# Fourteen projections of a two-block layer: 512-column products whose halves are added on eviction

### What does this kernel compute?

```python
n = rmsnorm(h, g_mix[l])
proj = n @ w_in[l]
(b_gate, c_gate, h_conv, q, k_c, v_c, k_s, v_s, k_w, v_w, g_br, g_conv, g_attn) = split(proj)
u = c_gate * h_conv                              # short_conv_mixer
up = jnp.pad(u, ((0, 0), (CONV_WIDTH - 1, 0), (0, 0)))
conv = sum(up[:, k:k + S, :] * conv_w[k] for k in range(CONV_WIDTH))
y_conv = (b_gate * conv) @ w_conv_out
# ... attention with k_w, then the gated mix, the FFN, and the second block
```

### What does the change do?

The two products of the later keys and the twelve of the convolution branch go from `stationary` (24 matmuls of 256 columns, both parts of the activations accumulated into one half of a bank) to `both` (8 matmuls of 512 columns, which leave the two parts in the two halves, and 8 of 256). ScalarE copies the second half of the bank to SBUF (`low_part`), and VectorE adds the first half to it (`summed`) before what it did with the bank earlier. Two evictions of keys and four of the gate that ScalarE did alone before are now done by the two engines together.

```diff
 # ScalarE
+            def low_part(done, count, c, slot):
+                e.wait_ge(done, count)
+                e.activation(SGC[:, slot, :], B[c][:, S:2 * S], ACT.Copy).then_inc(low_act, 1)
 ...
-                    keys(1, c)
+                    low_part(keys_pe, 3 + c, c, 6 + c)
 ...
-                        e.wait_ge(cg_pe, 2 * i + c + 1)
-                        if i == 1:
-                            e.wait_ge(conv_lo, c + 1)
-                        e.activation(CG[:, c, :], B[c][:, 0:S], ACT.Copy).then_inc(cg_sb, 1)
+                        low_part(cg_pe, 2 * i + c + 1, c, c)
                         yield
                     hi(u + 3)
-                    yield
-                    yield
+                    for c in range(2):
+                        low_part(up_pe, 2 * i + c + 1, c, 2 + c)
+                        yield
                     hi(u + 4)
-                    yield
-                    convolved(2 * i)
-                    yield
+                    for c in range(2):
+                        low_part(bg_pe, 2 * i + c + 1, c, 4 + c)
+                        if c == 1:
+                            convolved(2 * i)
+                        yield
 # VectorE
+            def summed(c, slot, count, dst):
+                e.wait_ge(low_act, count)
+                return e.tensor_tensor(dst, B[c][:, 0:S], SGC[:, slot, :], ALU.add)
 ...
+                    summed(c, 6 + c, c + 1, KT[:, 1, c, :]).then_inc(keys_sb, 1)
 ...
+                        if i == 1:
+                            e.wait_ge(conv_lo, c + 1)
+                        summed(c, c, 6 * i + c + 3, CG[:, c, :]).then_inc(cg_sb, 1)
 ...
-                        e.wait_ge(up_pe, n + 1)
+                        own.step(summed(c, 2 + c, 6 * i + c + 5, SGC[:, 2 + c, :]))
                         e.wait_ge(cg_sb, n + 1)
 ...
-                        e.tensor_tensor(UP[:, c, 2:258], B[c][:, 0:S], CG[:, c, :], ALU.mult).then_inc(up_sb, 1)
+                        own.wait()
+                        e.tensor_tensor(UP[:, c, 2:258], SGC[:, 2 + c, :], CG[:, c, :], ALU.mult).then_inc(up_sb, 1)
 ...
+                        own.step(summed(c, 4 + c, 6 * i + c + 7, SGC[:, 4 + c, :]))
                         own.wait()
-                        e.wait_ge(bg_pe, n + 1)
-                        e.tensor_tensor(CG[:, c, :], B[c][:, 0:S], CG[:, c, :], ALU.mult).then_inc(bg_sb, 1)
+                        e.tensor_tensor(CG[:, c, :], SGC[:, 4 + c, :], CG[:, c, :], ALU.mult).then_inc(bg_sb, 1)
 # TensorE, the same for cg, up and bg
-                    keys(U_FILL, 1, c)
+                    take(c, keys_sb, c + 3)
+                    both(U_FILL, 128 * c, B[c], 0, c == 0).then_inc(keys_pe, 1)
 ...
-                        stationary(u, 128 * c, B[c][:, 0:S], 0, c == 0).then_inc(cg_pe, 1)
+                        both(u, 128 * c, B[c], 0, c == 0).then_inc(cg_pe, 1)
```

### What does the profiler show before the change?

The page is one execution under the profiler, slowest core; times in us unless marked ns, Lnnn a source line. Parts: engine busy times, 40 slices in busy tenths (PEclk is TensorE's granted clock), DMA queues, the critical chain, the costliest instruction groups (busy, mean ns, idle before and its releaser), DMA issues.

```text
span 744.1 us, 11570 instructions
## 1 busy us (share of the span) xinstructions
PE 739.4 (99%) x4557; PEld 640.3 (86%) x4557; DVE 517.9 (70%) x834; ACT 415.9 (56%) x788; POOL 66.5 (9%) x103
## 2 busy tenths in 40 slices
PE   9999999999999999999999999999999999999998
PEld 8999989877788888888888888887888888888886
DVE  5784777795756677887367757898667777447762
ACT  6475557456454456565356547697646656346640
POOL 7300000000010000530000004400100000000000
PEclk9999999999999999999999999999999999999999
DMA  8998454343355546656655562735355655656511
GB/s 261 296 316 270 94 116 147 113 151 114 133 170 197 182 150 219 201 211 227 190 174 203 170 226 60 253 117 179 109 166 170 195 200 175 221 169 193 203 57 56
DMA packets 99209, 131.26 MB, mean 176 GB/s; under 512 B 5357, under 2 KB 79163, under 8 KB 99156
## 3 DMA queue, kind: packets, MB, share of 16 engines
q1 hardware_dynamic: 96564, 125.58, 52.5%
q0 software_dynamic: 2304, 4.43, 2.7%
q10 hardware_dynamic: 288, 0.52, 0.2%
HBM read 128.68 MB, written 1.84 MB: 175 GB/s over the span
## 4 chain that ended last, share of the span: by engine, by line
PE 97%; DVE 2%; ACT 1%; issue 0%; POOL 0%; POOLq 0%
PE B L1631 39%; PE B L1597 22%; PE B L1602 11%; PE B L1586 11%; PE B L1812 2%; PE B L1859 2%; PE B L1822 2%; PE B L1644 1%; PE B L1695 1%; DVE LO L1007 1%; PE B L1638 1%; PE B L1815 1%; PE B L1839 1%; PE B L1740 1%; PE B L1798 0%; PE B L1739 0%
## 5 line engine op out<-in xcount | busy, mean ns | idle before, releaser
L1007 DVE TENSOR_TENSOR LO<-RAW,HI 128x1024 fp32r<-128x1024 f32 x236 | 282.4, 1235 | 100.7 <-ACT HI L543 100.2
L1631 PE MATMUL B<-HI,AA 128*128 128x512 f32 (+1 forms) x960 | 286.4, 376 | 0.3 <-DVE AA L1013 0.2
L543 ACT ACTIVATE HI<-RAW 128x1024 fp32r<-128x1024 f32 (+1 forms) x240 | 236.9, 1038 | 61.4 <-PE B L1631 57.8
L1631 PEld LDWEIGHTS B<-HI,AA 128*128 128x128 f32 x960 | 175.7, 188 | 33.0 <-issue 1.1
L1597 PE MATMUL B<-AA,HI 128*128 128x512 f32 x704 | 179.2, 393 | 0.0
L1631 PE MATMUL B<-LO,AA 128*128 128x512 f32 (+1 forms) x480 | 178.5, 372 | 0.0
L1597 PEld LDWEIGHTS B<-AA,HI 128*128 128x128 f32 x704 | 126.7, 189 | 23.0 <-issue 0.7
L1631 PEld LDWEIGHTS B<-LO,AA 128*128 128x128 f32 x480 | 90.6, 189 | 14.7
L1602 PEld LDWEIGHTS B<-AA,LO 128*128 128x128 f32 x704 | 96.6, 190 | 7.1
L1602 PE MATMUL B<-AA,LO 128*128 128x256 f32 x704 | 98.8, 282 | 0.0
L1586 PE MATMUL B<-AA,HI 128*128 128x256 f32 x448 | 83.1, 286 | 0.0
(11 more groups left out here) (313 smaller groups left out, 634.1 us busy)
## 6 DMA issues: line engine op xcount, KB each, us to landing
RAW<-in_w_in SPq DMA_DIRECT2D x29, 1024.0 KB, 5.5
RAW<-in_w_gate SPq DMA_DIRECT2D x22, 1024.0 KB, 5.4
RAW<-in_w_up SPq DMA_DIRECT2D x22, 1024.0 KB, 5.4
RAW<-in_w_down SPq DMA_DIRECT2D x22, 1024.0 KB, 5.0
RAW<-in_w_in SPq DMA_DIRECT2D x10, 512.0 KB, 6.3
RAW<-in_w_attn_out SPq DMA_DIRECT2D x4, 1024.0 KB, 5.1
RAW<-in_w_o SPq DMA_DIRECT2D x4, 1024.0 KB, 5.0
RAW<-in_w_out SPq DMA_DIRECT2D x4, 1024.0 KB, 5.0
```

The costliest lines, as they stand in the source:

```text
L543: e.activation(pieces(HI, NSPL, i, k), pieces(RAW, NRAW, i, k), ACT.Copy).then_inc(split_hi, 1)
L1007: e.tensor_tensor(pieces(LO, NSPL, i, k), pieces(RAW, NRAW, i, k), pieces(HI, NSPL, i, k), ALU.subtract).then_inc(split_lo, 1)
L1631: x = e.matmul(dst, a, w[:, t, c0:c0 + n], start=(first and t == 0 and k == 0), stop=(last and t == nk - 1 and k == 2))
```

### What were the times without the change?

| | |
|---|---|
| three runs | 745.41 us median (744.83 to 745.76) |
| profiled execution | 745.85 us, its span 744.1 us, granted clock 1.00 |
| busy share | PE 99%, DVE 70%, ACT 56% |
| 132 to 141 us | DVE busy 8.69 of 9 us, ACT 4.62 |
| L792, ACT copy of a bank's second half in the FFN | 372 ns |
| L1329, DVE sum of both halves in the FFN | 418 ns |
| ACT split of a 1 MB unit (L543 x2) at 138.38 us | 2.00 us |

### What happened to the run time?

Run time stayed within half a per cent, up by 0.38%.

The changed kernel takes 748.20 us (median of 7 runs, 747.06 to 750.40) against 745.76 us for the kernel before (7 runs, 744.83 to 745.92): a ratio of 1.0038, 95% interval 1.0028 to 1.0047. It is slower, by about 2.4 us at the median. The profiled execution is the longest of the seven, 750.40 us, with a span of 748.3 us.

The account below looks back on a forecast made before the run. TensorE was taken to bound the stretch from 84 to 142 us, while banks and weights are ready on time. The forecast was 745.4 + 1.6 (late gates) = 747.0 us, range 744.1 to 748.4.

Parts of the forecast that it names:

- two places with little slack: Banks for the second product of the pair at 116.49 us and the gates at 141.18: 0.34 and 0.49 us of slack.
- nothing later gives the time back: After the late gates, TensorE is busy to the end, so their delay of about 1.6 us stays.
- The saving of the products: Fourteen products on TensorE, each 2.79 us in place of 2.88, save about 1.2 us.
- The slacks: Bank 1 freed at 119.03 us for a start near 119.37, bank 0 at 140.69 for 141.18: 0.34 and 0.49 us.
- The second release: Bank 0, needed by the gates: two more sums and the delayed copy free it near 142.8 us, gates about 1.6 late.
- The first place: Second half of the pair at 116.49 us: bank 1 released 0.9 us later, TensorE about 0.55 us behind its old time.
- The sum: Whole kernel: 745.4 us plus 1.6 us for the late start of the gates gives 747.0 us.
- The strongest way to the other side: Softmax and split work ahead of both evictions follows TensorE's earlier finish; releases stay within slack, saving stands, 744.2 us.

### Why was the prediction right about the direction and short of the size?

**The main cause.** The change is slower because eight of the fourteen added sums on VectorE, with the copies ahead of them, free two PSUM banks too late, and TensorE, which had no wait in this stretch before, stands still at both. In the changed kernel it waits 1.05 us before a convolution product at 120.13 us and 1.78 us before the gates at 143.58 us. With only VectorE's sums for the up and b_gate products left out, copies kept, the kernel took 745.76 us against 745.89 for the kernel before: the whole loss was gone. With all sums kept, but ScalarE's copy put ahead of the weight split that it stands behind, it took 747.01 us and waited 0.99 and 1.36 us: the copy's place adds to the loss, but does not make it alone.

**Where it would happen was right.** The prediction named two places with little slack (the time between the release of a bank and the product that needs it): the second of the two convolution products that start at 116.49 us, and the first gate at 141.18 us. These are the only two waits of TensorE in the stretch. It also said that nothing later gives the time back: from the gates to the end of the span are 603.1 us before and 603.1 to 603.2 us in every experiment.

**The saving of the products was a little too large, and mattered less than it seemed.** It was put at 0.09 us a product, 1.2 us in all (14 x 0.09 is 1.26). Measured over seven products it is 0.07 us, 0.98 us in all. The Trainium skill, "TensorE: Matmul & The Clock Gate", section "Back-to-back issue gap", puts the gap of an isolated matmul of N columns at N/2.4 + 2.5 ns on the fast clock, and says that in a stream of weight loads and matmuls both set the spacing; an estimate by the isolated gap is 2.5 ns for a pair of 256 columns made one of 512, and 0.28 us for the 112 pairs. The trace, which is such a stream, does not agree with that estimate: 0.07 us over the eight pairs of a product is 9 ns a pair, and the measurement decides. With the new products and the old evictions, which leaves the low part's share out, the kernel took 745.35 us against 745.89 (ratio 0.9994, interval 0.9985 to 1.0003): about half of the saving at the median, though the interval holds all of it as well as none. With the old products and the new evictions it took 747.91 us, against 748.20 for the changed kernel, so beside late banks the saving of the products did not show: time saved ahead of a late bank becomes a longer wait for it.

**The slacks were read too large.** The prediction compared the end of VectorE's release with the start of a piece of the chain, and had 0.34 and 0.49 us. The timeline of TensorE in the kernel before has both products earlier:

```profile
119.21 0.40 PE L1586 MATMUL B<-AA,HI 128*128 128x256 f32 x2
...
141.01 0.40 PE L1631 MATMUL B<-HI,AA 128*128 128x512 f32 x1
```

The first is the product that the prediction has at 119.37 us, the second is the first gate. So the slacks were 119.21 - 119.03 = 0.18 us and 141.01 - 140.69 = 0.32 us.

**The second release was sized 0.4 us short.** This is the step that failed: "two more sums and the copy behind a delayed split free the bank near 142.8" us, 2.1 us later than before, for the bank that the gates need. Times are counted here from the first score matmul ahead of all changed products (73.12 us before, 73.48 in the changed kernel). So counted, the bank came free 2.48 us later (143.53 - 73.48 = 70.05 us, against 140.69 - 73.12 = 67.57). The parts are in VectorE's timeline, first before, then changed:

```profile
125.56 1.29 DVE L1140 TENSOR_REDUCE SM<-B 128x2 f32<-128x512 f32 x2 [3.43 <-PE B L1815]
```

```profile
126.51 1.29 DVE L1145 TENSOR_REDUCE SM<-B 128x2 f32<-128x512 f32 x2 [2.37 <-PE B L1831]
...
131.18 0.42 DVE L1194 TENSOR_TENSOR SGC<-B,SGC 128x256 f32<-128x256 f32 x1
131.71 0.43 DVE L1217 TENSOR_TENSOR UP<-SGC,CG 128x256 f32<-128x256 f32 x1
...
142.64 0.42 DVE L1194 TENSOR_TENSOR SGC<-B,SGC 128x256 f32<-128x256 f32 x1 [0.32 <-ACT SGC L705]
143.10 0.43 DVE L1229 TENSOR_TENSOR CG<-SGC,CG 128x256 f32<-128x256 f32 x1
```

The row maxima of the softmax (L1140, L1145), for which VectorE waits on TensorE, start 0.59 us later, after TensorE's first wait; each of two up sums takes 0.53 us with the wait for its own result, where the instruction alone takes 0.42; the copy is waited for 0.32 us; the last sum takes 0.46. That is 0.59 + 2 x 0.53 + 0.32 + 0.46 = 2.43 us. With the slack 0.17 us too large as well, the gates start 2.21 us late by the trace, where 1.6 was forecast.

**The first place came out near by luck.** The product there starts 0.56 us behind (120.13 - 73.48 = 46.65 us, against 119.21 - 73.12 = 46.09), where 0.55 was forecast. But the release was 0.69 us later and not 0.9, and the slack 0.18 us and not 0.34: two misses that cancel.

**A term was put at nothing.** The sum held only the late start of the gates. About 0.35 us of the median's 2.44 lies outside the span of the profile, which runs from the first instruction to the last: the device time less the span is 1.69 to 1.78 us in every run of the kernel before for which both are on record, and 2.06 to 2.15 us in all seven of the changed kernel. It goes with the up sums: with only VectorE's sums for the up products, and the waits for their results, left out it is 1.70 to 1.80 us again. What makes it is open. The other 2.1 us agree with the 2.21 us by which the gates are late in the trace.

**The clock was left out of the prediction.** In the profiled execution the granted clock was a mean of 0.91 between 141 and 160 us, after TensorE's 1.78 us of waiting: 512-column matmuls went 0.43 us apart where they go 0.23 apart at full clock, and the first gate product took 1.7 us longer. That is the lower of the two levels, 1.2 in place of 2.4 GHz, as the Trainium skill has them in "TensorE: Matmul & The Clock Gate", section "What's actually happening"; the spacing in this trace agrees with it. Of the seven runs only the two longest, 750.03 and 750.40 us, have a mean clock below 1.000, so it bears on them and not on the median.

**The strongest way to the other side** was that the work ahead of both evictions would follow TensorE's earlier finish. In the traces it did not: with the new products and the old evictions, the first release followed the landing of a weight unit that ScalarE waits for (0.86 us later from one trace to the other, with the release 0.85 us later).

### What carries over to other kernels?

Before speeding up an engine that is busy all the time, list what it takes from the others and how early each of these is ready: a wait that is not in the trace may lie 0.2 us under the surface, and what a shorter product saves can then turn into idle time. Work that is added to an engine with 70% busy time is not free when that engine runs in program order: count the queue from its last real idle time up to each release, with the work that frees no bank in question itself, as the up sums here. Read a slack from starts in one view, not across two.

### What did the runs show of the hardware that was not expected?

Two transfers that are fast elsewhere landed only after a slow one. GpSimd starts a 768 KB copy to DRAM at 73.4 to 74.7 us that takes 34.9 to 36.0 us. Two weight units of 1 MB, whose kind takes 5.5 us at the median over the kernel before, are issued on SyncE's queue meanwhile. These are the answers on the ring of raw weights, 78 to 95 us, in the kernel before and the changed one (first and last issue; time to landing):

```profile
L378 SPq DMA_DIRECT2D RAW<-in_w_in x2: 367/368/368, 80.8 to 93.6; - x2
...
DMA to landing us min/median/max: 20.7/25.7/30.6
```

```profile
L379 SPq DMA_DIRECT2D RAW<-in_w_in x2: 368/368/368, 83.9 to 93.8; - x2
...
DMA to landing us min/median/max: 20.7/24.3/27.8
```

The first unit is issued 3.1 us later in the changed kernel and lands 0.3 us later (80.8 + 30.6 = 111.4, 83.9 + 27.8 = 111.7). In all eight traces it lands 1.9 to 2.2 us after the end of the slow copy, whenever it was issued. No run moved the copy, so that it is what holds the unit back stays an inference. That the landing sets the first bank's release is what the two traces with the old evictions show.

The drop of the clock is not settled either. It followed 1.78 us of waiting in one trace; after 1.46 us with the old products, and after 1.32 to 1.36 us in two others, the gates ran at full clock.
